# A third place for the high part of one slab per projection, and unused products on TensorE in three norms

### What does this kernel compute?

```python
def rms_norm(x, g):
    xf = x.astype(jnp.float32)
    y = xf * lax.rsqrt(jnp.mean(xf * xf, axis=-1, keepdims=True) + NORM_EPS)
    return (y * g.astype(jnp.float32)).astype(x.dtype)

def conv_ffn(h, w_up, conv_w, conv_b, w_down):
    u = causal_dwconv(h @ w_up, conv_w, conv_b)
    gate, up = jnp.split(u, 2, axis=-1)
    return (jax.nn.silu(gate) * up) @ w_down

def second_block(x, ...):
    for i in range(DEPTH_2):          # 2 layers: an even mixer, then an odd one
        h = rms_norm(x, pre_g)
        h = mixer(h, w_in, ..., w_out)        # even_mixer or odd_mixer
        x = x + rms_norm(h, post_g)
        h = conv_ffn(rms_norm(x, ffn_pre_g[i]), ffn_w_up[i], ffn_conv_w[i], ffn_conv_b[i], ffn_w_down[i])
        x = x + rms_norm(h, ffn_post_g[i])
    return x
```

### Which lines change?

Slab 2 (counted from 0) of each of the four late projections takes its high part in a third place, `w_third`, in a part of the work area, and waits for no earlier slab. ScalarE makes it between the root and the copy of the spread (`wide_keep`); VectorE makes its rest right behind the low parts of x. The other slabs go on alternating between the two places. TensorE runs plain 128-row products of constants into a bank that nobody reads: in each of the three norms one of 256 columns ahead of the token sums, one of 256 behind them, and three of 512 behind the spread. In fpost0 the wait for copied banks stands ahead of the token sums and asks for one copy more.

```diff
+        w_third = alias("w_third", [P, SLAB], 4 * SLAB)
...
-        def split(gvs):
-            split_slabs.extend(g for g, _ in gvs)
+        high_place, high_before, high_holder = [], [], {}
+        def split(gvs, third=None):
+            for i, (g, _) in enumerate(gvs):
+                n = len(split_slabs)
+                place = 2 if i == third else n % 2
+                high_before.append(high_holder.get(place))
+                high_holder[place] = g
+                high_place.append(place)
+                split_slabs.append(g)
             return len(split_slabs) - len(gvs)
+        def high_of(n, words):
+            return w_third[:, 0:words] if high_place[n] == 2 else w_high[:, high_place[n], 0:words]
...
             loaded(act, g)
-            if n >= 2:
-                _, used, count = slabs[split_slabs[n - 2]]
+            if high_before[n] is not None:
+                _, used, count = slabs[high_before[n]]
                 act.wait_ge(used, count)
-            else:
+            elif n < 2:
                 act.wait_ge(sem("moe_used"), high_free[n])
...
-        EV_SPLIT = split([ev_cq, ev_kv] + ev_dq + ev_dk + ev_dv)
+        EV_SPLIT = split([ev_cq, ev_kv] + ev_dq + ev_dk + ev_dv, third=2)
-        UP_SPLIT[0], DOWN_SPLIT[0] = split(ffn_w[0][0]), split(ffn_w[0][1])
+        UP_SPLIT[0], DOWN_SPLIT[0] = split(ffn_w[0][0], third=2), split(ffn_w[0][1])
-        OD_SPLIT = split(OD_SLABS)
+        OD_SPLIT = split(OD_SLABS, third=2)
-        UP_SPLIT[1], DOWN_SPLIT[1] = split(ffn_w[1][0]), split(ffn_w[1][1])
+        UP_SPLIT[1], DOWN_SPLIT[1] = split(ffn_w[1][0], third=2), split(ffn_w[1][1])
...
+        def keep_busy(pe, b, n, w=S):
+            for _ in range(n):
+                pe.matmul(bank[b][:, 0:w], ident, const[:, 0:w], start=True, stop=True)
...
-        def gain_x_act(act, name, ready, gain, behind=0):
+        def gain_x_act(act, name, ready, gain, third, behind=0):
...
             wide_part(act, name)
             wide_root(act, name)
+            split_act(act, third)
             wide_keep(act, name)
...
+            keep_busy(pe, 4, 1, HALF)
             token_sums(pe, "evpost", True)
+            keep_busy(pe, 4, 1, HALF)
             wide_spread(pe, "evpost")
+            keep_busy(pe, 4, 3)
...
                 if i == 0:
+                    pe.wait_ge(sem("down_copied"), 3)
+                    keep_busy(pe, DOWN_ORDER[2], 1, HALF)
                     token_sums(pe, "fpost0", True)
-                    pe.wait_ge(sem("down_copied"), 2)
+                    keep_busy(pe, DOWN_ORDER[2], 1, HALF)
                     wide_spread(pe, "fpost0")
+                    keep_busy(pe, DOWN_ORDER[2], 3)
...
+            keep_busy(pe, 4, 1, HALF)
             token_sums(pe, "odpost", True)
+            keep_busy(pe, 4, 1, HALF)
             wide_spread(pe, "odpost")
+            keep_busy(pe, 4, 3)
...
             def ffn_dve(i):
                 low_x_dve(dve, f"fpre{i}", low_ff, lambda k: col("ffn_pre_g_2", DT * i + k))
+                split_dve(dve, UP_SPLIT[i] + 2)
                 dve.wait_ge(*wide_step(f"fpre{i}", "kept"))
...
-                    split_dve(dve, UP_SPLIT[i] + j + 2)
+                    if j:
+                        split_dve(dve, UP_SPLIT[i] + j + 2)
```

More of the change, by code:

```diff
@@ L419, in halves @@
             words, shape = shape_of[g]
-            return shape(w_high[:, n % 2, 0:words]), shape(ring_low[:, slot_of(g), 0:words])
+            return shape(high_of(n, words)), shape(ring_low[:, slot_of(g), 0:words])
         def ready_pe(pe, g):
@@ L432, in split_act @@
             loaded(act, g)
-            if n >= 2:
-                _, used, count = slabs[split_slabs[n - 2]]
+            if high_before[n] is not None:
+                _, used, count = slabs[high_before[n]]
                 act.wait_ge(used, count)
-            else:
+            elif n < 2:
                 act.wait_ge(sem("moe_used"), high_free[n])
             words = shape_of[g][0]
-            act.activation(w_high[:, n % 2, 0:words], slab_view(g)[:, 0:words], ACT.Copy).then_inc(sem("split_high"), 1)
+            act.activation(high_of(n, words), slab_view(g)[:, 0:words], ACT.Copy).then_inc(sem("split_high"), 1)
         def split_dve(dve, n):
@@ L447, in split_dve @@
             words = shape_of[g][0]
-            dve.tensor_tensor(ring_low[:, slot_of(g), 0:words], slab_view(g)[:, 0:words], w_high[:, n % 2, 0:words].bitcast(F32),
+            dve.tensor_tensor(ring_low[:, slot_of(g), 0:words], slab_view(g)[:, 0:words], high_of(n, words).bitcast(F32),
                               ALU.subtract).then_inc(sem("split_low"), 1)
@@ L1934, in _ @@
             gain_x_act(act, "evpre", lambda k: (sem("scattered"), (PAIRS - 1) * DT + k + 1), lambda k: col("ev_pre_g_2", k),
-                       behind=DT)
-            split_act(act, EV_SPLIT + 2)
+                       EV_SPLIT + 2, behind=DT)
             for n in range(3):
@@ L1971, in ffn_act @@
                 gain_x_act(act, f"fpre{i}", lambda k: added(("evpost", "odpost")[i], k + 1),
-                           lambda k: col("ffn_pre_g_2", DT * i + k))
+                           lambda k: col("ffn_pre_g_2", DT * i + k), UP_SPLIT[i] + 2)
                 cb, cw = VEC["ffn_conv_b_2"] + 44 * i, VEC["ffn_conv_w_2"] + 132 * i
                 for j in range(FT):
-                    split_act(act, UP_SPLIT[i] + j + 2)
+                    if j:
+                        split_act(act, UP_SPLIT[i] + j + 2)
                     for b in range(2):
@@ L2007, in _ @@
             ffn_act(0)
-            gain_x_act(act, "odpre", lambda k: added("fpost0", k + 1), lambda k: col("od_pre_g_2", k))
-            for n in range(2, len(OD_SLABS)):
+            gain_x_act(act, "odpre", lambda k: added("fpost0", k + 1), lambda k: col("od_pre_g_2", k), OD_SPLIT + 2)
+            for n in range(3, len(OD_SLABS)):
                 split_act(act, OD_SPLIT + n)
@@ L2194, in _ @@
             low_x_dve(dve, "evpre", low_ev, lambda k: col("ev_pre_g_2", k))
+            split_dve(dve, EV_SPLIT + 2)
             dve.wait_ge(*wide_step("evpre", "kept"))
@@ L2205, in _ @@
                 n = evin_tiles[i][0] - evin_tiles[0][0]
-                if (i + 1 == len(evin_tiles) or evin_tiles[i + 1][0] != evin_tiles[i][0]) and n + 2 < 8:
+                if (i + 1 == len(evin_tiles) or evin_tiles[i + 1][0] != evin_tiles[i][0]) and 0 < n < 6:
                     split_dve(dve, EV_SPLIT + n + 2)
@@ L2283, in _ @@
             low_x_dve(dve, "odpre", low_od, lambda k: col("od_pre_g_2", k))
+            split_dve(dve, OD_SPLIT + 2)
             dve.wait_ge(*wide_step("odpre", "kept"))
@@ L2292, in _ @@
                 n = [x[0] for x in OD_SLABS].index(odin_tiles[i][0])
-                if (i + 1 == len(odin_tiles) or odin_tiles[i + 1][0] != odin_tiles[i][0]) and n + 2 < len(OD_SLABS):
+                if (i + 1 == len(odin_tiles) or odin_tiles[i + 1][0] != odin_tiles[i][0]) and 0 < n < len(OD_SLABS) - 2:
                     split_dve(dve, OD_SPLIT + n + 2)
```

### What does the profiler show before the change?

How to read it: one execution, slowest core, us unless ns; L and a number is a source line. 1 busy time by engine, 2 the same in 40 slices (tenths; PEclk the granted TensorE clock), 3 DMA queues, 4 the chain that set the end, 5 groups by cost and what they waited for, 6 DMA issues and landing times.

```text
span 2200.1 us, 23201 instructions
## 1 busy us (share of the span) xinstructions
PE 2043.0 (93%) x9591; PEld 1313.8 (60%) x9591; DVE 929.5 (42%) x1407; ACT 693.7 (32%) x1160; POOL 13.9 (1%) x28
## 2 busy tenths in 40 slices
PE   4999969999999889987999999998997799999999
PEld 2654533333333268454478887876975447888787
DVE  1165032112212144687256665335345435666533
ACT  4145211111111041464243333233116543333323
POOL 1000000000000000000000000000000000000000
PEclk8999979999999999998899999998999799999999
DMA  9449249999999942100223332221220012333211
GB/s 311 125 146 310 105 167 409 409 409 409 409 409 409 408 142 82 58 1 1 77 65 92 93 96 96 96 96 58 96 77 1 0 39 77 96 96 96 96 58 38
DMA packets 199306, 344.10 MB, mean 156 GB/s; under 512 B 15035, under 2 KB 137515, under 8 KB 196003
## 3 DMA queue, kind: packets, MB, share of 16 engines
q1 hardware_dynamic: 197584, 340.46, 43.5%
q0 software_dynamic: 944, 1.91, 0.4%
q10 hardware_dynamic: 675, 0.27, 0.1%
HBM read 340.50 MB, written 2.11 MB: 156 GB/s over the span
## 4 chain that ended last, share of the span: by engine, by line
PE 86%; DVE 6%; ACT 3%; DMA 3%; issue 1%; ACTq 0%; DVEq 0%; SPq 0%
PE bank L1690 20%; PE bank L1081 15%; PE bank L1707 11%; PE bank L1558 9%; PE bank L1574 5%; PE bank L1519 3%; PE bank L1479 3%; PE bank L1033 2%; PE bank L669 2%; PE bank L1021 2%; PE bank L685 2%; PE bank L704 1%; DVE work L773 1%; PE bank L1095 1%; PE bank L922 1%
## 5 line engine op out<-in xcount | busy, mean ns | idle before, releaser
L1690 PE MATMUL bank<-h_high,w_high 128*128 128x512 f32 x640 | 253.5, 396 | 6.9 <-DVE ring_low L448 6.9
L441 ACT ACTIVATE w_high<-ring 128x2048 fp32r<-128x2048 f32 x86 | 163.3, 1903 | 293.5 <-PE bank L1690 187.4
L1690 PE MATMUL bank<-h_high,ring_low 128*128 128x512 f32 x640 | 255.1, 399 | 0.0
L1690 PE MATMUL bank<-low_ff,w_high 128*128 128x512 f32 x640 | 251.5, 393 | 0.0
L448 DVE TENSOR_TENSOR ring_low<-ring,w_high 128x2048 fp32r<-128x2048 f32 x86 | 196.1, 2283 | 103.7 <-ACT w_high L441 103.6
L1707 PE MATMUL bank<-ff_split,w_high 128*128 128x512 f32 x704 | 223.1, 397 | 1.6 <-DVE work L2249 1.6
L1707 PEld LDWEIGHTS bank<-ff_split,w_high 128*128 128x128 f32 x704 | 132.6, 188 | 36.3 <-DVE work L2249 2.4
L1690 PEld LDWEIGHTS bank<-h_high,w_high 128*128 128x128 f32 x640 | 120.8, 189 | 38.0 <-DVE ring_low L448 7.8
L1707 PE MATMUL bank<-ff_split,ring_low 128*128 128x512 f32 x352 | 139.5, 396 | 0.0
L1690 PEld LDWEIGHTS bank<-low_ff,w_high 128*128 128x128 f32 x640 | 120.7, 189 | 28.7
L1690 PEld LDWEIGHTS bank<-h_high,ring_low 128*128 128x128 f32 x640 | 120.8, 189 | 27.6
(11 more groups left out here) (303 smaller groups left out, 3199.1 us busy)
## 6 DMA issues: line engine op xcount, KB each, us to landing
ring<-in_ffn_w_up SPq DMA_DIRECT2D x88, 512.0 KB, 5.0
ring<-in_w_down SPq DMA_DIRECT2D x28, 1024.0 KB, 18.5
ring<-in_w_gate SPq DMA_DIRECT2D x27, 1024.0 KB, 18.4
ring<-in_w_up SPq DMA_DIRECT2D x27, 1024.0 KB, 18.2
ring<-in_w_ada SPq DMA_DIRECT2D x24, 1024.0 KB, 6.9
ring<-in_ffn_w_down SPq DMA_DIRECT2D x22, 1024.0 KB, 4.8
work<-in_w_down SPq DMA_DIRECT2D x20, 1024.0 KB, 18.5
work<-in_w_gate SPq DMA_DIRECT2D x18, 1024.0 KB, 18.4
```

Source lines behind the costliest of these rows:

```text
L441: act.activation(w_high[:, n % 2, 0:words], slab_view(g)[:, 0:words], ACT.Copy).then_inc(sem("split_high"), 1)
L1690: mm = pe.matmul(bank[n % 6][:, :], st[k], mv[k], start=(k == 0), stop=(k == len(st) - 1))
```

### How fast was the old version?

| | us |
|---|---|
| time, median of 3 runs (2200.55 to 2203.79) | 2200.68 |
| the profiled execution's own time | 2201.87 |
| its span in the trace | 2200.1 |
| TensorE (PE) busy | 2043.0 (93%) |
| VectorE (DVE) busy | 929.5 (42%) |
| ScalarE (ACT) busy | 693.7 (32%) |
| share of TensorE in the chain that ended last | 86% |
| share of VectorE, ScalarE in that chain | 6%, 3% |

### What happened to the run time?

Change in run time: -1.2%.

The kernel takes 2175.18 us (median of 4 runs, 2173.61 to 2178.07) against 2200.62 us before (median of 4 runs, 2200.55 to 2203.79). The ratio is 0.9882, with a 95% interval of 0.9869 to 0.9894. The profiled execution took 2173.61 us; its span is 2171.8 us.

A forecast was written before the change was run, and what follows sets the result against it. TensorE was taken to bound the kernel (busy 93% of the span, 86% of the last chain). 2200.7 - 20.5 (third place) - 5 (unused products) = 2175 us, between 2169 and 2183; faster by over 0.2%: 0.95.

The forecast's parts named there:

- The four waits: Late projections: TensorE's 3.5 us stand for the rest of slab 2 goes in each of four, 14 us in all.
- the half clock behind them: First 24 products after each stand in the late projections: 7.22 us against 5.58, 1.6 us more, 6.6 us for four.
- 20.5 us predicted: Late projections: total gain from the third place, all on the path, about 20.5 us.
- No new wait: Late projections: slab 3 is wanted about 3.5 us earlier but still comes some 3 us ahead of TensorE.
- a wait that only moves on by one slab: Strongest way to slower: slab 3 waits at half clock; with products and early subtraction causing delays, 2205.4 us; slower had 0.02.
- The unused products: Gaps of three norms: holding the clock there saves up to some 10 us; 5 us counted, as holding was unsure.
- a spread at full clock: Norms: the spread takes 0.91 us at full clock against 2.09 us measured before, 1.2 us more.
- the three wide products: Behind the spread in each norm: they need about 1.3 us of a 2.8 us gap.
- a narrow one ahead of the sums: Ahead of the token sums in each norm: an unused product can cost 0.2 us.

### Why was the prediction right, and where a size was off?

**The main cause.** The gain, 25 us between the medians, comes mostly from making slab 2's high part early, in a third place. The kernel with that alone took 2183.11 us, 18 us (15 to 21) under the kernel before in the same comparison; the unused products alone gave 4.6 us (2.6 to 6.6). The two together gave a ratio of 0.9882, which is 26 us (23 to 29). The sum of the two alone, 22.7 us, is lower, but the intervals overlap.

The early split takes two things, a free place and an earlier turn on ScalarE and VectorE. The timeline of the kernel before, at the end of the late beginning of the first feed-forward (start us, us, engine, line, operation), shows both gates:

```profile
1123.16 0.71 PE L1033 MATMUL bank<-low_ff,w_high 128*128 128x512 f32 x2
1123.44 0.60 ACT L915 ACTIVATE root<-bank 128x512 f32<-128x512 f32 x1 [9.13 <-PE bank L950]
...
1123.96 1.91 ACT L441 ACTIVATE w_high<-ring 128x2048 fp32r<-128x2048 f32 x1
```

TensorE's last two products with the high part of slab 0, whose place slab 2 was to take, end at about 1123.9 us; ScalarE stands in front of the copy of the spread (L915) for 9.13 us and begins the split right behind it, at 1123.96. By these rows the place alone would have left the split there where it was, and the earlier turn alone would have moved it by about 0.1 us. That is argued from the trace; every run with the third place had both.

**The four waits, predicted at 14 us, and the half clock behind them, at 6.6 us.** Both hold in kind and nearly in size. In all four late projections the waits of 3.5 us for the rest of slab 2 are gone from the trace. The clock's share was measured by itself: with the waits kept and filled with unused products, so that only the idleness went, the kernel gained 6.4 us (4.4 to 8.6), and slab 2 began at a granted clock of 1.00 where it was 0.53. Together 19.4 us can be read from the four stretches of the trace, against 20.5 us predicted: 13.7 us ahead of slab 2's first product and 5.7 us behind it.

**No new wait.** The prediction let slab 3 come some 3 us ahead of TensorE. It comes 3.2 us ahead in the first feed-forward, and the danger that the prediction named, a wait that only moves on by one slab, did not occur: no wait for a slab's rest is left.

**The unused products, predicted at 5 us of a possible 10.** The direction held. The three norms gave 6.8 us between the two profiled executions, and the products alone gave 4.6 us by their times. In the norm behind the even mixer the spread fell from 2.09 to 1.17 us, and the first four products of the next projection from 2.08 to 1.19 us. The prediction took 0.91 us for a spread at full clock, which is what one right behind other products takes; here, behind a wait, it takes 1.17 us at a granted clock of 1.00.

Not all of the 6.8 us is the products' doing. In the norm behind the first feed-forward the gain was 2.23 us, from 13.69 to 11.46 us. In the two other kernels that have no unused products in the norms, the one with the third place alone and the one with the waits filled, the spread there ran at full clock all the same (1.14 us), and the stretch took 12.32 and 12.33 us. With the unused products but without the third place that spread ran at half clock (2.08 us). So the narrow products do not settle the clock in this norm, and against the two kernels without them only about 0.9 us of its gain is left for the products.

**The step that was mis-sized.** The prediction let the three wide products need about 1.3 us of the 2.8 us until the next tiles are ready, and a narrow one ahead of the sums 0.2 us. They need twice that, 2.7 us for the three at full clock, and the trace records each of them as two matmuls (start us, us, engine, line, operation):

```profile
1085.88 2.74 PE L940 MATMUL bank<-const 128*128 128x512 f32 x6
```

In the chain of waits an unused product of 256 columns takes 0.43 us at full clock, so one of 512 columns takes about 0.87 us (an estimate, twice that), against 0.236 us for the fp32r products of that shape in the projection (24.51 us for 104). The Trainium skill, "FP8 and Floating Point Precision", TensorE Precision Notes, says that full float32 takes four passes through the array; the trace agrees, as the ratio is 3.7. With the two narrow products the spread of the norm behind the even mixer began 2.68 us after the output projection's end; before, it began 2.31 us after it.

At full clock the three just fit the gap. At half clock they do not. In the norm behind the first feed-forward the clock fell during them (granted clock 0.62 from 1470.34 to 1474.50 us), and the timeline shows them running past the first tile, which was ready at 1473.14 us:

```profile
1470.13 4.42 PE L940 MATMUL bank<-const 128*128 128x512 f32 x6
...
1472.42 0.72 ACT L1003 ACTIVATE h_high<-xT,vec 128x512 fp32r<-128x512 f32 x1 [1.74 <-DVE xT L991]
...
1473.99 1.49 PE L1038 MATMUL bank<-h_high,w_high 128*128 128x512 f32 x4
```

That start is 0.85 us late because of work that nobody reads. The norm still gained against the execution before: the clock was back for the real products (1.00 from 1474.50 us on). That the total met the forecast of 2175 us to within 0.2 us is luck: the third place gave a little less than its 20.5 us, the unused products were priced at half of what they cost, and the 5 us for the norms was a guess at half of what was possible.

### What carries over to other kernels?

A double buffer that is right in the steady state can still cost a wait where a stage starts: there the first slabs are used together, and the third finds no place free. One more place, used once, takes that away if idle memory is at hand and if the work gets an earlier turn, in a stretch in which its engines wait anyway. Price such a wait with the slow clock behind it: here each wait of 3.5 us cost a further 1.6 us. If a gap of TensorE cannot be closed, products that nobody reads can hold the clock or bring it back, as in the norm behind the even mixer, though not everywhere. What of them does not fit the gap, at half clock too, delays the real products (0.85 us in one norm here), and an f32 product costs almost four times an fp32r one.

### What did the runs show of the hardware that was not expected?

The clock behind one and the same gap is not the same in the profiled executions of the six kernels, one of each. In the even attention, which no kernel here changed, TensorE stands 2.5 us ahead of a projection. In the kernel before, the products behind it ran at full clock (chain of waits: start us, us, what; then the window with its granted clock):

```profile
905.05 2.48 issue
907.53 10.70 PE bank L1081 x24
```

```profile
909.00:911.00 2.00, 2.00 (x6) 0.56 (x5) 1.97 (x2) 1.38 (x3) 0.00 (x0) 1.00 0.00 0
```

With the third place alone, behind the same 2.5 us, the same 24 products took 1.7 us more, with a stretch at half clock:

```profile
900.33 2.47 issue
902.80 12.39 PE bank L1098 x24
```

```profile
904.30:906.30 2.00, 2.00 (x4) 0.56 (x3) 1.97 (x2) 0.59 (x1) 0.00 (x0) 0.51 0.00 0
```

They took 12.38 us in the whole change, 12.39 us with the narrow products left out of it, 12.27 us with the waits filled, and 10.70 us with the unused products alone. So a gap of 2.5 us is neither safe nor lost here: whether the clock falls behind it may depend on when it comes. The Trainium skill, "TensorE: Matmul & The Clock Gate", Part 1, says that the number of slow matmuls at the start of a kernel varies from run to run, since the chip looks at the engine's activity on a beat of its own; these traces agree with that for a gap inside the kernel, with 10.70 against 12.39 us. No run here placed the gap on purpose, so that cause is argued and not shown.
